# Branch factors, last tiles and value banks of a two-model transformer kernel in another order

**Profile.** The page is one execution under the profiler, slowest core; times in us unless marked ns, Lnnn a source line. Parts: engine busy times, 40 slices in busy tenths (PEclk is TensorE's granted clock), DMA queues, the critical chain, the costliest instruction groups (busy, mean ns, idle before and its releaser), DMA issues.

```text
span 3344.4 us, 49035 instructions
## 1 busy us (share of the span) xinstructions
PE 3301.0 (99%) x19302; PEld 2866.8 (86%) x19302; DVE 2159.7 (65%) x3009; ACT 1635.3 (49%) x2765; POOL 951.9 (28%) x890
## 2 busy tenths in 40 slices
PE   8999999999999999999999999999999999999998
PEld 7888888888888888788888888888778888888887
DVE  6668577654576657778674567555777765457654
ACT  5456554443444445555443344444655544444443
POOL 2434243210132223346320023212336421013221
PEclk9999999999999999999999999999999999999999
DMA  7545445755555553545555555554454555555554
GB/s 251 193 145 164 164 157 192 233 189 193 185 190 190 195 178 117 174 154 179 187 188 190 190 188 189 189 196 165 137 169 159 183 187 191 187 191 189 190 193 141
DMA packets 187419, 605.52 MB, mean 181 GB/s; under 512 B 36501, under 2 KB 41477, under 8 KB 187190
## 3 DMA queue, kind: packets, MB, share of 16 engines
q1 hardware_dynamic: 187190, 602.39, 54.7%
HBM read 600.08 MB, written 8.00 MB: 182 GB/s over the span
## 4 chain that ended last, share of the span: by engine, by line
PE 89%; DVE 5%; ACT 4%; issue 1%; DMA 0%; POOL 0%; DVEq 0%; POOLq 0%; SPq 0%; ACTq 0%
PE ps L1642 88%; DVE wl L2240 3%; ACT wh L1988 1%; PE ps L1645 1%; ACT sS L2084 1%; DVE sS L2244 1%; ACT tA L1988 0%; ACT sS L2073 0%; DVE den L2382 0%; DVE xr L2240 0%; DMA wt<-in_w_in 0%; DVE x L2248 0%; ACT ua L1988 0%; DVE qa L2248 0%; DVE qb L2248 0%
## 5 line engine op out<-in xcount | busy, mean ns | idle before, releaser
L1642 PE MATMUL ps<-x,wh 128*128 128x512 f32 x4880 | 1733.5, 399 | 13.5 <-DVE x L2248 12.2
L2240 DVE TENSOR_TENSOR wl<-wt,wh 128x1024 fp32r<-128x1024 f32 x1098 | 1468.3, 1369 | 283.4 <-ACT wh L1988 268.7
L1642 PE MATMUL ps<-x,wl 128*128 128x256 f32 x4880 | 1370.1, 281 | 0.0
L1988 ACT ACTIVATE wh<-wt 128x1024 fp32r<-128x1024 f32 x1098 | 1111.2, 1053 | 217.3 <-PE ps L1642 190.1
L1642 PEld LDWEIGHTS ps<-x,wh 128*128 128x128 f32 x4880 | 917.5, 188 | 231.9 <-DVE wl L2240 11.0
L1642 PEld LDWEIGHTS ps<-x,wl 128*128 128x128 f32 x4880 | 925.1, 190 | 0.4
L1642 PE MATMUL ps<-ua,wh 128*128 128x512 f32 (+1 forms) x2432 | 837.8, 390 | 8.9 <-DVE xr L2240 5.1
L2240 DVE TENSOR_TENSOR tB<-ps,tA 128x256 f32<-128x256 f32 x497 | 207.5, 422 | 796.0 <-ACT tA L1988 795.3
L1988 ACT ACTIVATE tA<-ps 128x256 f32<-128x256 f32 x497 | 187.3, 380 | 1055.6 <-PE ps L1642 1050.9
L1642 PE MATMUL ps<-ua,wl 128*128 128x256 f32 x2368 | 664.4, 281 | 0.0
L1642 PEld LDWEIGHTS ps<-ua,wh 128*128 128x128 f32 x2432 | 452.7, 188 | 108.8 <-issue 6.4
(11 more groups left out here) (235 smaller groups left out, 1628.7 us busy)
## 6 DMA issues: line engine op xcount, KB each, us to landing
wt<-in_w_up SPq DMA_DIRECT2D x384, 512.0 KB, 4.1
wt<-in_w_down SPq DMA_DIRECT2D x384, 512.0 KB, 4.6
wt<-in_w_in SPq DMA_DIRECT2D x202, 512.0 KB, 4.4
wt<-in_w_o SPq DMA_DIRECT2D x64, 512.0 KB, 4.4
wt<-in_w_out SPq DMA_DIRECT2D x32, 512.0 KB, 4.3
wt<-in_wkv SPq DMA_DIRECT2D x16, 512.0 KB, 3.9
wt<-in_cw SPq DMA_DIRECT2D x8, 512.0 KB, 5.8
wt<-in_wq SPq DMA_DIRECT2D x8, 512.0 KB, 4.3
```

Source lines behind the costliest of these rows:

```text
L1642: return eng.matmul(o, l, r, start=start, stop=stop, skip_group_check=True)
L1988: return eng.activation(o, i, ACT.Copy, **kw)
L2240: return eng.tensor_tensor(o, a, b, op)
```

**Old kernel.**

| what | value |
|---|---|
| median of three runs | 3344.09 us |
| profiled execution, its own time | 3346.3 us |
| its span | 3344.4 us |
| TensorE matmul, busy | 3301.0 us (99%) |
| VectorE, busy | 2159.7 us (65%) |
| ScalarE, busy | 1635.3 us (49%) |
| GpSimd, busy | 951.9 us (28%) |
| chain that ended last, share of TensorE | 89% |

**Reference program.**

```python
# first block
x = x + jnp.concatenate([out_a, out_b, out_c], axis=-1) @ w_out[l]
h = rms_norm(x, norm_xattn[l])
...
o = jnp.einsum('bhsm,bmhd->bshd', p, kv[:, :, 1]).reshape(bsz, S, X_WIDTH)
x = x + o @ xattn_wo[l]                  # the memory's output projection
h = rms_norm(x, norm_mlp[l])
x = x + jnp.square(jax.nn.relu(h @ w_up[l])) @ w_down[l]
# each of the two layers behind it
mix = jnp.concatenate([rmsnorm(oa, out_gain_a[l]), rmsnorm(ob, out_gain_b[l]),
                       rmsnorm(oc, out_gain_c[l])], axis=-1)
x = x + jnp.einsum('bse,ed->bsd', mix, w_o[l])
h = rmsnorm(x, norm_mlp[l])
u = jax.nn.relu(jnp.einsum('bsd,df->bsf', h, w_up[l]))
x = x + jnp.einsum('bsf,fd->bsd', u * u, w_down[l])
```

**Patch.** It does five things. The turned values `vx`, `vsl` and the second `vc2` use bank `bP` in place of `bM`. Three units get `early`, which runs the deferred splits at `n == 3` as well. In thin units one deferred entry may be left in the queue. A branch's factor and its split become two steps, and the split is put into `late`, which runs at `n == 13`. The consumers on ScalarE and VectorE take the split from the new step `bsplit`.

```diff
+def vbank(name, i):
+    return "bP" if name in ("vx", "vsl") or name == "vc2" and i else "bM"
...
-    def unit(parts, nk, src, thin=False, stages=(8,), ahead=2):
+    def unit(parts, nk, src, thin=False, stages=(8,), ahead=2, early=False):
...
                 if n == 3:
                     run_all(at3)
+                    if early:
+                        run_deferred()
                 if n == 10:
                     run_all(at10)
                 if n in stages:
                     run_deferred()
                     step_bg()
-                elif deferred and len(parts) > 1:
-                    run_deferred()
+                elif len(parts) > 1:
+                    while len(deferred) > (1 if thin else 0):
+                        deferred.pop(0)()
...
-            take("bM", "bM", name, i)
+            take(vbank(name, i), vbank(name, i), name, i)
...
-            give("bM", tick("a_v", name, i))
+            give(vbank(name, i), tick("a_v", name, i))
...
-                      stages=((8,), (8,), (3, 10, 15), (7, 13))[i])
+                      stages=((8,), (8,), (3, 10, 15), (7, 13))[i], early=i == 0)
...
-                last_up = unit([(True, True, ev_up(i))], KT, X2)
+                last_up = unit([(True, True, ev_up(i))], KT, X2, early=hf == 0 and i == 0)
...
+        def branch_split(key, slot):
+            step("bsplit", key, slot)
+            out_tile(slot, key)
...
                 step("branch", key, slot + i)
                 tick("v_branch", *key)
-                out_tile(slot + i, key)
+                late.append(lambda key=key, o=slot + i: branch_split(key, o))
...
-            last_in = unit([(True, True, ev)], KT, X2)
+            last_in = unit([(True, True, ev)], KT, X2, early=l == 1 and t == ORDER2[0])
...
                     stt(d, d, gain(G_OUT2 + 16 * l, go), rB[1][:, :], ALU.mult, ALU.mult).then_inc(S.v_branch)
-                    low(slot, d, k)
+                elif kind == "bsplit":
+                    k, slot = key
+                    low(slot, (qb if k[1] == "B" else qa)[:, k[2], :], k)
```

More of the change, by code:

```diff
@@ L1256, in gen @@
                 step("vturn", name, (l, i), j)
-                take("bM", "bM", name, (l, i))
+                take(vbank(name, i), vbank(name, i), name, (l, i))
                 give(("vtm2", j), tick("t_vturn", name, (l, i)))
-                give("bM", tick("a_v", name, (l, i)))
+                give(vbank(name, i), tick("a_v", name, (l, i)))
             spawn(gen())
@@ L1737, in vturn @@
                 w.wait_ge(d_ident, 16)
-                let_go(w, "bM", name, i)
-                turn(bM[:, 0:P], src[:, 0:P])
-                turn(bM[:, P:T], src[:, P:T]).then_inc(S.t_vturn)
+                b = vbank(name, i[1] if isinstance(i, tuple) else i)
+                let_go(w, b, name, i)
+                turn({"bM": bM, "bP": bP}[b][:, 0:P], src[:, 0:P])
+                turn({"bM": bM, "bP": bP}[b][:, P:T], src[:, P:T]).then_inc(S.t_vturn)
             def gates_turn():
@@ L2126, in _ @@
                         let_go(w, "bv", i)
-                    copy(place(name, i), bM[:, 0:T].rearrange("p (a b) -> p a b", a=2)).then_inc(S.a_v)
+                    copy(place(name, i), {"bM": bM, "bP": bP}[vbank(name, i[1] if isinstance(i, tuple) else i)][:, 0:T].rearrange("p (a b) -> p a b", a=2)).then_inc(S.a_v)
                 elif kind == "gates":
@@ L2221, in _ @@
                     copy((qb if br == "B" else qa)[:, i, :], bO[:, 0:T]).then_inc(S.a_kept)
-                elif kind == "branch":
+                elif kind == "bsplit":
                     k, slot = key
```

**Predicted.** TensorE was taken to bound the kernel everywhere, busy for 3301.0 of 3344.4 us. The terms 0.8 + 2 x 0.7 = 2.2 us gave a forecast of 3342 us, from 3338.5 to 3346.

**Effect.** Change in run time: -0.26%.

With the change the kernel takes 3334.61 us (median of 8 runs, 3331.77 to 3338.65) against 3342.92 us before (8 runs, 3340.05 to 3345.14); the ratio is 0.9974, with a 95% interval of 0.9966 to 0.9983. That is 8.3 us between the medians, and 3334.61 us lies outside the range that was forecast.

The account below looks back on a forecast made before the run.

Parts of the forecast that it names:

- the term for these stretches: Branch factors, two in a row: VectorE waits less for ScalarE; a third of TensorE's 2.04 us idle, 0.7 us per layer.
- The other bank for the turned values: Turned values in another bank: counted as nothing, since no wait on such a bank stands out.
- The slow rival: Held split late at the feed-forward's first unit, turned values waiting in their new bank, clock falling: about 3351 us, chance 0.04 slower.
- The held pair: Memory's output projection, last unit's second pair: split goes behind two additions and two weight splits, removing 0.8 us of waits.
- The early calls: Last tiles' splits move only past matmul steps on another engine; VectorE's and ScalarE's orders stay, so nothing gained.

Follow-up runs that it names:

- a second measurement: The whole change run again, unedited, beside the kernel before: 3332.32 us against 3340.25 us, ratio 0.9971 (0.9960 to 0.9983).
- only the pairing: Kernel before, with two branch factors followed directly by their two splits, without the later place in the unit: 3340.58 us, ratio 0.9999.

**Why the prediction was wrong.**

The direction was right and the size was not: 2.2 us were forecast, with 89 chances in 100 for less than 0.2% either way, and about 8 us came (8.3 us between the medians, 7.9 us in a second measurement; ratios 0.9974 and 0.9971).

**Main cause: VectorE's waits between branch factor and split.** In each layer's output projection the kernel before made VectorE write a factor, wait 0.48 us for ScalarE's rounded half, and then write the rest, tile by tile. From one pair of sums to the next it took 7.06 to 7.35 us with that order and 6.63 to 6.92 us with two factors before two splits, while a unit of products, 16 blocks, takes TensorE 5.6 to 6.1 us. VectorE thus fell behind unit by unit, until all three banks held sums that it had not yet taken. TensorE's waits for it in the first layer, in the kernel before and then with the change (start, us, operation, idle time before it and its releaser):

```profile
1504.39 0.47 PE L1642 MATMUL ps<-ua,wh 128*128 128x512 f32 x1 [0.73 <-DVE tB L2240]
...
1511.44 0.47 PE L1642 MATMUL ps<-ua,wh 128*128 128x512 f32 x1 [1.17 <-DVE tB L2240]
```

```profile
1504.27 0.48 PE L1655 MATMUL ps<-ua,wh 128*128 128x512 f32 x1 [0.16 <-DVE tB L2254]
```

With the change VectorE is still slower than TensorE, but it falls behind less, and the four units with branch factors end before that costs TensorE more than 0.16 us. From the first weight split of the stretch to the fourth pair of sums it took 28.24 us before and 25.97 us after, 2.27 us less, and TensorE came out 2.35 us earlier in this layer and 2.24 us in the other. With the branch part alone these were 2.25 and 2.22 us; with everything but the branch part they were 0.00 and 0.10 us. That is 4.6 us, the largest piece. The step that failed is the term for these stretches, in which TensorE was idle for 2.04 us: "I count a third of it, 0.7 us per layer". It was mis-sized by a factor of three. The prediction had named the mechanism and the idle time, and then took a share of that time with no row behind the share. The waits for sums that free a bank told it: they stood at 5.2 us in the kernel before, and 1.9 and 2.0 us of them lay in these two stretches.

The Trainium skill, "PSUM — Partial Sum Buffer", section "Engine vs sequencer instructions", calls the queues of ScalarE, VectorE and GpSimdE strict first-in, first-out. The trace agrees: behind a 0.48 us wait the next factor, which does not need what is waited for, began only after the split, 0.34 us after the split's start.

**Second cause: the bank.** The other bank for the turned values was counted "as nothing, since no wait on one stands out", and that step failed too. A wait for a bank is not listed under the bank's name but under the copy that empties it. TensorE's list of the kernel before has two such lines (total us, times, longest us):

```profile
PE ps L1645 <- ACT vc L1988: 1.1, 2, 0.6
PE ps L1645 <- ACT kc L1988: 1.0, 1, 1.0
```

ScalarE's copy of `kc` held one turn of values for 1.0 us, and its copy of the first `vc2` held the second for 0.6 us in each layer. With only the other bank these places were 1.18, 0.79 and 0.75 us shorter, 2.7 us in all, and the kernel took 0.9989 (0.9980 to 0.9999) of the time. The slow rival, turned values that wait behind other users of the new bank, did not come: with the change neither line is left. Its time, about 3351 us, had no sum behind it.

**The held pair.** The forecast said that in the memory's output projection only one pair of splits moves, worth 0.8 us of waits. The trace has those waits gone and TensorE 1.27 us further at 514.2 us, the seam to the feed-forward, and 0.72 and 1.28 us in the two other traces with that part (everything but the branch part, and the whole change once more), against 0.02 us at most in the four without it. In the next 15 us, however, every trace is later than the kernel before, by 0.15 to 3.31 us. Part of that goes with the granted clock: from 514 to 519 us it was 1.00 in the kernel before, with the change and with the bank alone, and 0.66 to 0.70 with the branch part alone, the early calls alone, everything but the branch part, and the change once more. Where traces of like clock are compared over both stretches, the held pair is worth 0.2 to 0.8 us. So the step holds in kind, and in size to about half a microsecond.

**The early calls.** They were forecast to change nothing, and alone they give 1.0000 (0.9991 to 1.0009); every engine's instructions stood in the same order as before.

**The sum.** 4.6 + 2.7 + 0.2 to 0.8 is 7.5 to 8.1 us, near the 8.3 and 7.9 us between the medians. The traces agree once the first quarters of the three feed-forwards are left out, where the same products run at one of two rates from one execution to the next: from the first weight product to the last the rest is 7.5 and 8.1 us shorter in the two traces of the whole change, 4.9 us with only the branch part, 2.1 us with everything but it, 2.5 us with only the other bank, and 0.6 and 0.2 us longer with only the early calls and only the pairing (whose trace lost 3.31 us behind the seam). What does not fit so well are two median times: the branch part by itself, 0.9994 (0.9986 to 1.0003), and the pairing without the later place, 0.9999 (0.9990 to 1.0008), in which the 3.8 to 4.5 us seen at the place are not seen in the total. The distance between the whole change (0.9974 and 0.9971) and all of it but the branch part (0.9986) is 4 to 5 us and does fit, but the intervals are wide enough for much else. Parts of the time that no part of the change touches differ from execution to execution by about as much as the pieces; whether one kernel meets them more often than another is open.

**What to carry to other kernels.**

An engine that is busy for 65% of the span can hold up one that is busy for 99% of it, over a stretch of 28 us: compare, stretch by stretch, its time from one repeated step to the next with that of the engine it feeds. Where it is the slower one, its lag grows with every step until the buffers between the two are used up, and from there each wait inside its in-order queue comes through to the other; so put two independent first halves before the two dependent second halves. Read a wait list by what the releasing instruction frees, not only by what it writes: a copy out of a shared bank is a wait for the bank.

**What the runs showed of the hardware beside that.**

TensorE has two steady pitches for the same alternation of weight loads and products: 353 and 347 ns per block of 512 and 256 columns, at a granted clock of 1.00 in both. The first quarter of each feed-forward settles in one or the other after its first units, mostly until its end, while the later three quarters ran at 347 ns in all traces. The granted clock of 1.00 is the 2.4 GHz level, so the two pitches are not its two levels. The same instructions gave 353 ns in all three feed-forwards in one execution and in two of three in another; that is 2.9 to 3.2 us each. In units at either pitch the other engines' steps stand at the same offsets from the unit's start, to 0.02 us, and what decides between the pitches was not found.

The Trainium skill, "TensorE: Matmul & The Clock Gate", section "Wait — 56ns, not 53.3ns?", gives the warm start-to-start time of matmuls back to back as columns over 2.4 GHz and about 2.5 ns; an estimate from that is 768 / 2.4 + 5 = 325 ns a block. The measured 347 and 353 ns, with a weight load to each product, are longer, and the measurement decides.
